# Value projection of a decoder step: high and low weights in one 512-column product, second halves added by VectorE

**Trace summary.** How to read it: one execution, slowest core, us unless ns; L and a number is a source line. 1 busy time by engine, 2 the same in 40 slices (tenths; PEclk the granted TensorE clock), 3 DMA queues, 4 the chain that set the end, 5 groups by cost and what they waited for, 6 DMA issues and landing times.

```text
span 986.7 us, 23586 instructions
## 1 busy us (share of the span) xinstructions
PE 972.8 (99%) x10123; PEld 795.0 (81%) x10123; DVE 524.0 (53%) x907; ACT 382.8 (39%) x573; POOL 91.1 (9%) x103
## 2 busy tenths in 40 slices
PE   8999999999999999999999999999999999999996
PEld 8999999699999999999999988854564564465454
DVE  5999865478666665667797745521221111222113
ACT  6776443356555554444864514520010020011003
POOL 5222021001000000011031211200000000000000
PEclk8999999999999999999999999999999999999998
DMA  9445669945555564345465997869999999999981
GB/s 363 167 156 187 245 239 386 399 154 209 178 191 184 202 234 161 129 140 198 146 247 211 356 388 282 331 244 382 425 422 397 426 422 422 418 423 422 414 376 46
DMA packets 34826, 279.31 MB, mean 283 GB/s; under 512 B 3936, under 2 KB 4192, under 8 KB 6960
## 3 DMA queue, kind: packets, MB, share of 16 engines
q1 hardware_dynamic: 33776, 273.00, 70.9%
q0 software_dynamic: 960, 4.97, 1.3%
HBM read 272.46 MB, written 5.50 MB: 282 GB/s over the span
## 4 chain that ended last, share of the span: by engine, by line
PE 94%; DVE 2%; ACT 2%; issue 1%; DMA 1%; SPq 0%; DVEq 0%; ACTq 0%
PE ps L2174 29%; PE ps L1726 17%; PE ps L1727 17%; PE ps L1728 17%; PE ps L2095 2%; PE ps L1972 1%; PE ps L2006 1%; PE ps L1992 1%; PE ps L1946 1%; PE ps L2194 1%; PE ps L2186 1%; ACT whi L646 1%; PE ps L1871 1%; DMA raw<-dense_in_dram 1%; DVE wlo L1061 1%
## 5 line engine op out<-in xcount | busy, mean ns | idle before, releaser
L1061 DVE TENSOR_TENSOR wlo<-raw,whi 128x1024 fp32r<-128x1024 f32 (+1 forms) x180 | 238.0, 1339 | 85.8 <-ACT whi L646 79.7
L1726 PE MATMUL ps<-a_hi,whi 128*128 128x264 f32 x928 | 267.0, 288 | 3.1 <-DVE a_lo L1101 2.4
L1727 PE MATMUL ps<-a_lo,whi 128*128 128x264 f32 x928 | 264.3, 285 | 0.0
L1728 PE MATMUL ps<-a_hi,wlo 128*128 128x264 f32 x928 | 264.2, 285 | 0.0
L646 ACT ACTIVATE whi<-raw 128x1024 fp32r<-128x1024 f32 (+1 forms) x179 | 191.7, 1084 | 134.2 <-PE ps L1728 126.3
L1726 PEld LDWEIGHTS ps<-a_hi,whi 128*128 128x128 f32 x928 | 176.1, 190 | 5.1 <-issue 1.6
L1727 PEld LDWEIGHTS ps<-a_lo,whi 128*128 128x128 f32 x928 | 176.2, 190 | 0.3
L1728 PEld LDWEIGHTS ps<-a_hi,wlo 128*128 128x128 f32 x928 | 175.3, 189 | 0.0
L2174 PE MATMUL ps<-raw,xg 128*32 128x352 f32 x1280 | 98.2, 460 | 0.4 <-ACT xg L961 0.4
L2174 PE MATMUL ps<-wide,xg 128*32 128x352 f32 x1280 | 97.0, 459 | 0.0
L2174 PEld LDWEIGHTS ps<-wide,xg 128*32 128x32 f32 x1280 | 41.2, 110 | 52.0 <-issue 51.7
(11 more groups left out here) (334 smaller groups left out, 1514.3 us busy)
## 6 DMA issues: line engine op xcount, KB each, us to landing
raw<-dense_in_dram SPq DMA_DIRECT2D x59, 1024.0 KB, 4.8
raw<-moe_in_dram SPq DMA_DIRECT2D x32, 1408.0 KB, 11.0
wide<-moe_in_dram SPq DMA_DIRECT2D x32, 1408.0 KB, 9.7
raw<-gu_in_dram SPq DMA_DIRECT2D x22, 1024.0 KB, 4.8
raw<-moe_in_dram SPq DMA_DIRECT2D x12, 1536.0 KB, 11.0
wide<-moe_in_dram SPq DMA_DIRECT2D x12, 1536.0 KB, 13.9
raw<-cache_in_dram SPq DMA_DIRECT2D x12, 1024.0 KB, 8.5
wcache<-cache_in_dram SPq DMA_DIRECT2D x12, 1024.0 KB, 7.5
```

What stands on the lines that cost most here:

```text
L1061: dve.tensor_tensor(wlo[m % 4][:, 0:w], raw[:, k % RAWS, c:c + w], whi[m % 4][:, 0:w].bitcast(f32), ALU.subtract).then_inc(lo_done, 1)
L1726: pe.matmul(out, w_hi, m_hi_, start=first, stop=False)
L1727: pe.matmul(out, w_hi, m_lo_, start=False, stop=False)
L1728: return pe.matmul(out, w_lo, m_hi_, start=False, stop=last)
```

**Starting point.**

| | before |
|---|---|
| time, median of 3 (lowest to highest) | 987.47 us (986.74 to 988.13) |
| the profiled execution: time, span | 988.46 us, 986.7 us |
| TensorE busy, products | 972.8 us, 99% of the span |
| TensorE weight loads busy | 795.0 us, 81% |
| VectorE busy | 524.0 us, 53% |
| ScalarE busy | 382.8 us, 39% |
| mean granted TensorE clock | 0.993 of full speed |
| chain that ended last | TensorE 94%, VectorE 2%, ScalarE 2% |
| VectorE busy between 77.0 and 100.0 us (value chunks of layer 0) | 21.87 us |
| TensorE busy in the same stretch | 23.00 us, granted clock 1.00 |
| VectorE busy between 503.4 and 526.8 us (layer 1) | 23.33 us |

**Reference program.**

```python
def memory_kv(mem, g_mem, w_k, w_v):
    bsz = mem.shape[0]
    m = rms_norm(mem, g_mem)
    k = (m @ w_k).reshape(bsz, N_MEM, N_MEM_HEADS, MEM_HEAD_DIM)
    v = (m @ w_v).reshape(bsz, N_MEM, N_MEM_HEADS, MEM_HEAD_DIM)
    return k, v

def layer(l, x, k, v, conv_buf, lru_buf, lru_h, p):
    y, conv_buf, lru_buf, lru_h = mixer(rms_norm(x, p['norm_mix'][l]), conv_buf, lru_buf, lru_h, p, l)
    x = x + y
    x = x + cross_attn(rms_norm(x, p['norm_xattn'][l]), k, v, p['w_q'][l], p['w_o'][l])
    ...
```

**Modification.** The high and low weight buffers become one tile, `w_both`, in which the high and the low half chunk lie at a fixed distance. For a stationary block of high memory one product now moves both: its first 256 output columns take the high weights, the next 256 the low weights. A second product, with low memory stationary, moves the high weights and adds to the first 256 columns. So there are two loads of memory and two products where there were three and three. At eviction ScalarE writes the scaled first halves, as before, and counts them on a new semaphore; VectorE then scales the second halves, adds them in place, and signals `evac`. In VectorE's order the additions stand among the subtractions for the coming chunks.

```diff
-        whi = [sb(f"whi{i}", [128, HW], f32r) for i in range(4)]
-        whi_at = nc.sbuf_base - 16 * HW
-        wlo = [sb(f"wlo{i}", [128, HW], f32r) for i in range(4)]
-        wlo_at = nc.sbuf_base - 16 * HW
+        w_both = sb("w_both", [128, 2, 4, HW], f32r)
+        whi, wlo = ([w_both[:, half, i] for i in range(4)] for half in range(2))
+        whi_at, wlo_at = nc.sbuf_base - 32 * HW, nc.sbuf_base - 16 * HW
...
+        value_part = sem("value_first_halves")
...
                         for t in range(MT):
-                            ins = act.activation(vt[:, t, j * 256:j * 256 + 256], ps[:, 2 * (k % 2) + t, 0:256],
-                                                 ACT.Copy, scale=rcol[:, 2 * t:2 * t + 1])
-                        ins.then_inc(evac, 1)
+                            act.activation(vt[:, t, j * 256:j * 256 + 256], ps[:, 2 * (k % 2) + t, 0:256],
+                                           ACT.Copy, scale=rcol[:, 2 * t:2 * t + 1]).then_inc(value_part, 1)
...
+                def value_add(j):
+
+                    for t in range(MT):
+                        dve.wait_ge(value_part, MT * (4 * l + j) + t + 1)
+                        v = vt[:, t, j * 256:j * 256 + 256]
+                        ins = dve.scalar_tensor_tensor(out=v, in0=ps[:, 2 * ((V + j) % 2) + t, 256:512],
+                                                       scalar=rcol[:, 2 * t:2 * t + 1], in1=v, op0=ALU.mult, op1=ALU.add)
+                    ins.then_inc(evac, 1)
+
                 lo(0, V + 2, 0)
                 recurrence()
-                for k in (V + 1, V + 2):
-                    lo(0, k + 2, 0)
-                    lo(0, k + 2, 1)
+                for j in range(2):
+                    value_add(j)
+                    lo(0, V + j + 3, 0)
+                    lo(0, V + j + 3, 1)
+                value_add(2)
                 lo(0, V + 5, 0)
+                value_add(3)
                 group_norm(f"co{l}", sc, "g_co")
                 lo(0, V + 5, 1)
...
-                        last = mm3(ps[:, 2 * (k % 2) + t, 0:256], m_hi[:, i, m], m_lo[:, i, m],
-                                   whi[h][:, w], wlo[h][:, w], i == 0, i == KT - 1)
+                        pe.matmul(ps[:, 2 * (k % 2) + t, :].rearrange("p (h c) -> p h c", h=2), m_hi[:, i, m],
+                                  w_both[:, :, h, w], start=i == 0, stop=i == KT - 1, skip_group_check=True)
+                        last = pe.matmul(ps[:, 2 * (k % 2) + t, 0:256], m_lo[:, i, m], whi[h][:, w], start=False,
+                                         stop=i == KT - 1, skip_group_check=True)
```

**Forecast.** TensorE was taken as the bound, VectorE only just ahead; TensorE's gain of at most 5.1 us is waited away and VectorE's sums cost 1.1 to 2.6 us a layer, 4.2 in all, giving 991.6 us, range 989.0 to 993.8.

**Outcome.** Slower: a run takes 1.6% more time than it did.

The changed kernel takes 1003.50 us (1001.79 to 1004.16) against 987.45 us: a ratio of 1.016, 95% interval 1.0147 to 1.0172, so 16 us slower. The span of its profiled execution is 1002.0 us against 986.7, 15.3 us more.

The account below looks back on a forecast made before the run.

Parts of the forecast that it names:

- the fourth value chunk, for its low weights: In a layer's value chunks: low weights come behind the first two additions, so TensorE's gain is first waited away there.
- the third of the key chunks behind, for its banks: After the recurrence: slack of some 0.9 us is used up and TensorE stands until about 114.4, 2.5 us later.
- 3.4 us a layer at the end of VectorE's run: Behind the recurrence: eight scaled sums per layer at 0.43 us each, moving the run's end from 111.0 to up to 114.4.
- VectorE works without a gap: From the recurrence's end at 92.55 to the first key eviction's end at 111.0, VectorE was taken as gapless; layer 1 likewise.
- the full clock throughout: For TensorE's products: the granted full clock, 2.4 GHz, at which 768 columns alone would take 0.32 us.
- The gain: In the value chunks' 128 groups: a pair near 0.32 us instead of 0.36 wins TensorE at most 5.1 us.
- The other side: In VectorE's run: additions fit into its stretched places, TensorE keeps nearly all its gain, about 983 us; faster 0.1.

**Why the prediction was wrong.**

The forecast was 991.6 us, 4 us slower; the kernel became 16 us slower, 1003.5 us. The direction was right and the size was four times too small.

**The main cause.** A chunk of 256 columns takes the PSUM banks of the chunk two before it, so the third of a layer's four value chunks waits until the first is evicted. Before, ScalarE did that eviction alone as soon as the chunk was done. In the changed kernel ScalarE's half of it is done at 83.8 us, but the release is VectorE's sum, and in VectorE's fixed order that stands behind the recurrence, at 92.33 us. TensorE had finished the second chunk at 87.9 and stood for 5.3 us in layer 0 and 5.8 us in layer 1: 11.1 of the 16 us. With the first sum alone moved ahead of the recurrence's scans the kernel took 995.3 us: half of the loss gone, with the same instructions on every engine. With the products of before and only the new eviction it took 1003.8 us, all of the loss.

**The step that failed.** The prediction went through what waits for VectorE and named two places where TensorE would stand: the fourth value chunk, for its low weights, which VectorE makes, and the third of the key chunks behind, for its banks, which VectorE frees. It knew the rule of the banks and applied it to the key chunks, but not to the value chunks, whose release was the very thing that the change moved. So it charged the sums by their length, 3.4 us a layer at the end of VectorE's run, and not by their place. The length was right: two sums took 0.87 us, 3.5 us for eight. The late release costs more than that before the second sum has begun.

**"VectorE works without a gap."** The forecast carried VectorE's run of before, gapless from 92.55 to the first key eviction, over to the changed kernel and added to it. But VectorE also waits for TensorE: the high weights of a later chunk, which ScalarE makes, go into buffers that an earlier chunk still reads. With TensorE late, VectorE stood 2.57 and 2.24 us itself, and the key eviction began at 118.24 us, 7.9 us later than before, where up to 3.4 were expected. The wait of the third key chunk, which was to carry the whole loss, is 0.7 us a layer. Something near the forecast is seen when the first sum is moved: then TensorE stands 2.0 and 2.1 us at the fourth value chunk and 0.6 and 0.7 us at the third key chunk, 5.4 us in all and, less the 1.3 us that the products win, 4.1, where 4.2 were forecast. That is in part luck: the fourth chunk waits there for the second sum, which frees its banks, and not for low weights. Even this took 995.3 us, above the range of the forecast, in part because the clock fell once.

**The clock was left out.** The prediction reckoned at the full clock throughout. Behind the waits the granted clock was 0.50, the level of 1.2 GHz, for 2.9 us in layer 0 and 6.0 us in layer 1. With idle products that kept TensorE busy through most of the wait, the clock stayed at 1.00, the chunk still started at VectorE's sum, and the time was 999.4 us: 4.1 us less, which is the clock's share: the third value chunk took 5.36 us from its first pair to its last in both layers, against 6.67 and 8.07. The Trainium skill, "TensorE: Matmul & The Clock Gate", part 1 on the clock gate, says that the engine goes back to 1.2 GHz when idle; these rows agree, with 0.50 behind the waits of 5.3 and 5.8 us.

**The gain was over-estimated.** The pair of products was taken at 0.32 us, the time of its columns alone; it took 0.35 us against 0.36, so 1.3 us in 128 pairs and not up to 5.1. Even that can't be seen: with the pair of products and no sums the kernel took 987.7 us against 987.6 (ratio 0.9991 to 1.0010), and TensorE stood 0.8 us for low weights, against 0.2 us before. A removed load is worth 0.01 us here: the loads were nearly hidden.

**The other side.** The way to a faster kernel was that the sums fit into stretched places of VectorE's run. The stretch did give way in part: the five subtractions, 7.47 us before, took 6.04 in the changed kernel. But that is 1.4 us against 3.5 us of sums, and the place of the sums and the size of the gain were against it as well.

**What to carry to other kernels.**

When a release of a buffer moves to another engine, look for the instruction ahead of it in that engine's order and for every wait on that semaphore; the price is how late the release comes, not how long the new instruction is. A run of work that is gapless in the trace need not stay so: ask what that engine waits for in turn when its consumer falls behind. Take the worth of a removed weight load from the spacing of product starts: where that goes with the columns, as here, 0.23 us at 512 and 0.12 at 256, the load is hidden and little is won. And count a wait of TensorE of some microseconds at more than its length, since the clock may fall behind it, as it did here for 4 us.

**What the runs showed of the hardware.**

- Products of 512 columns started 0.23 us before the next one, of 256 columns 0.12 us, each with a load of 128 columns: nearly in proportion to the columns. The Trainium skill, "TensorE: Matmul & The Clock Gate", section "Back-to-back issue gap", gives about 131 ns as the sustained spacing at 512 columns and 216 ns for a product by itself; the trace, with fp32r operands, is near the second and far from the first.
- Two waits of nearly one length, in the run with the first sum moved, had different ends: behind 2.0 us the clock stayed at 1.00, behind 2.1 us it was 0.52 over the next 3.5 us. Why is open.
- A product of fp32 operands with 128 columns appeared as two instructions, 80 for 40, that started 0.11 us apart, so 0.22 us in all. The Trainium skill, "FP8 and Floating Point Precision", section "TensorE Precision Notes", counts four passes for fp32; an estimate from that, four times 128 columns at 2.4 GHz, is 0.21 us, and the trace's 0.22 agrees.
